# A decoder layer in four stages: stages without clearing of semaphores, the first gather moved into the routing block, the gain applied to gathered tokens, and the last sum shared by three engines

## The edit

- The semaphores are not cleared between stages. GpSimd clears those of the projection at the start of `run_mix`, and the later stage waits on the earlier one's stores.
- `run_mix` stores the normed tokens before gain and bias are applied, as soon as they are normed but in SyncE's order behind the first expert's weights. ScalarE overwrites `h` in the turn-back only once that store has landed. The first gather is issued by GpSimd at the end of `run_mix`. The first piece of embedding weights is loaded there too.
- In `run_moe` gain and bias are applied to the gathered tokens after their transposes: half by VectorE in two operations, half by ScalarE in eight. TensorE transposes the next tokens before the hidden product's transposes.
- In `run_result` ScalarE weighs both results of token tiles 1 to 3, GpSimd adds the two, and VectorE adds the sum.

```diff
@@ run_mix, SyncE, ScalarE, GpSimd
+                sp.wait_ge(keep.xbc_stored, keep.xbc_stores)
...
                 for t in range(TT):
-                    sp.wait_ge(back_out, (t + 1) * (DK // 4))
-                    sp.dma_start(scr.h1[t * P:(t + 1) * P, :], h[:, t, :]).then_inc(h_stored, 16)
-                sp.wait_ge(h_stored, 16 * TT)
+                    sp.wait_ge(normed, t + 1)
+                    sp.dma_start(scr.h1[t * P:(t + 1) * P, :], h[:, t, :]).then_inc(h_stored[t], 16)
+                pg = keep.gain[:].rearrange("p a n -> p (a n)").rearrange("p (k n) -> p k n", n=UW)
+                sp.dma_start(pg, ple_gate_w[0].rearrange("(k p) n -> p k n", p=P)[:, :, 0:UW]).then_inc(keep.emb_here, 16)
+                sp.dma_start(keep.pw[:], ple_w[0].rearrange("(k p) n -> p k n", p=P)[:, :, 0:UW]).then_inc(keep.emb_here, 16)
...
                     act.wait_ge(turned_back, u + 1)
+                    if u % (DK // 4) == 0:
+                        act.wait_ge(h_stored[t], 16)
                     act.activation(h[:, t, cols], turn[u % 4][:], ACT.Copy).then_inc(back_out, 1)
...
+                pool.wait_ge(tokens_ready, 1)
+                pool.indirect_dma_start(out=keep.xg[:], out_offset=None, in_=scr.h1.rearrange("t (h c) -> (t h) c", h=2),
+                                        in_offset=bass.IndirectOffsetOnAxis(ap=keep.slot_token[:, 0:1], axis=0),
+                                        bounds_check=2 * SEQ - 1, oob_is_err=False).then_inc(keep.x_here, 16)
@@ run_moe
+        def x_by_vector(dve, done, count):
+            own, source, gains = x_parts(0)
+            every = (P, 2, KG // 2, CAP)
+            dve.tensor_tensor(own, source, gains[0].unsqueeze(3).broadcast_to(every), ALU.mult).then_inc(x_scaled, 1)
+            dve.wait_ge(x_scaled, count)
+            dve.tensor_tensor(own, own, gains[1].unsqueeze(3).broadcast_to(every), ALU.add).then_inc(done, 1)
+
+        def x_by_scalar(act, done):
+            own, source, gains = x_parts(1)
+            for h in range(2):
+                for kk in range(KG // 2):
+                    last = act.activation(own[:, h, kk], source[:, h, kk], ACT.Identity, bias=gains[1][:, h, kk:kk + 1],
+                                          scale=gains[0][:, h, kk:kk + 1])
+            last.then_inc(done, 1)
...
                             hidden(pe, j).then_inc(gu_used, 1)
+                        pe.wait_ge(x_here, 16 * (e + 2))
+                        turn_x(pe, x_turned, free=e + 1)
                         pe.wait_ge(hid_out, 1 + e + 1)
                         pe.wait_ge(act_ready, e + 1)
                         turn_hidden(pe).then_inc(hid_turned, 1)
                         embedding(n, i)
 
-                        pe.wait_ge(x_here, 16 * (e + 2))
-                        turn_x(pe, x_turned, free=2 * e + 1)
                         pe.wait_ge(act_ready, 1 + e + 1)
...
-                pool.wait_ge(token_ready, 1)
-                pool.wait_ge(xg_cleared, 1)
-                gather(x_here)
                 with pool.Fori(0, N_EXP // 2) as n:
                     for i in range(2):
                         e = 2 * n + i
 
-                        pool.wait_ge(token_ready, 1 + e + 1)
+                        pool.wait_ge(token_ready, e + 1)
                         gather(x_here)
                         pool.wait_ge(pair_ready, e + 1)
                         pool.wait_ge(y_out_ready, DN_BANKS * (e + 2))
                         scatter(i, y_stored[i])
@@ run_result
+                for stored, count in keep.y_stored:
+                    sp.wait_ge(stored, count)
...
+            @block.gpsimd
+            def _(pool):
+                for t in range(1, TT):
+                    pool.wait_ge(weighed, 2 * t)
+                    pool.tensor_tensor(y[0][:, t, :], y[0][:, t, :], y[1][:, t, :], ALU.add).then_inc(joined, 1)
...
+                def weigh(t):
+                    for n in range(2):
+                        act.wait_ge(y_here[n][t], 16)
+                        act.activation(y[n][:, t, :], y[n][:, t, :], ACT.Copy, scale=keep.gate[:, n, t:t + 1]).then_inc(weighed, 1)
+
+                weigh(1)
                 for t in range(TT):
+                    if t + 2 < TT:
+                        weigh(t + 2)
...
                 def add(t):
+                    if t:
+                        dve.wait_ge(joined, t)
+                        dve.tensor_tensor(res[:, t, :], y[0][:, t, :], res[:, t, :], ALU.add).then_inc(summed, 1)
+                        return
@@ decoder_layer
-            clear_semaphores()
+
+            still_used = [*keep.z_stored, keep.xbc_stored, *keep.pool_loads]
+            keep.spent = [s for s in taken if all(s is not u for u in still_used)]
...
+                for s in keep.spent:
+                    nc.release_semaphore(s)
                 run_moe(nc, k, w_gate, w_up, w_down, ple_w, ple_gate_w, scr, keep)
-                clear_semaphores()
                 run_result(nc, k, ln2_g, ln2_b, scr, keep, out)
```

More of the change, by code:

```diff
@@ L179, in run_projection @@
         skip_here, skip_spread = sem("skip_here"), sem("skip_spread")
-        taps_ready, conv_step, silu_done, conv_stored, passed_act = \
-            (sem(n) for n in ("taps_ready", "conv_step", "silu_done", "conv_stored", "passed_act"))
+        taps_ready, conv_step, silu_done, conv_stored = \
+            (sem(n) for n in ("taps_ready", "conv_step", "silu_done", "conv_stored"))
         dve_step = sem("dve_step")
@@ L212, in conv_count @@
             return 2 * CONV_TAPS * (t // 2 + 1) - 1 + t % 2
+        keep.z_stored, keep.z_stores = stored, 16 * (LAST + 1 - CONV_PANELS)
+        keep.xbc_stored, keep.xbc_stores = conv_stored, 16 * (1 + CONV_PANELS)
+        keep.pool_loads = [iq_here, heads_here]
         with nc.Block() as block:
@@ L874, in run_mix @@
             sem("mv_ready"), sem("var_ready"), sem("root_ready"), sem("rstd_ready"), sem("shift_ready")
-        normed, h_stored = sem("onormed"), sem("h_stored")
+        normed, h_stored = sem("onormed"), [sem(f"h_stored{t}") for t in range(TT)]
         rw = sb("router_sb", [P, DK, N_EXP])
@@ L947, in _ @@
                     sp.dma_start(xbc[:, n * half:(n + 1) * half, :], src[:, bc + n * half:bc + (n + 1) * half, :]).then_inc(xbc_here[1 + n], 16)
+                for t in range(TT):
+                    sp.wait_ge(keep.z_stored[t], keep.z_stores)
                 sp.dma_start(z[:], scr.zT.rearrange("(i p) n -> p i n", p=P)).then_inc(z_here, 16)
@@ L962, in _ @@
                     sp.dma_start(turned_rows[n * DK:(n + 1) * DK, :], v[0].rearrange("(k c) -> k c", c=P)).then_inc(p_here, 16)
-                sp.dma_start(p_in[:], p[0, 0].rearrange("(t p) n -> p t n", p=P)).then_inc(p_here, 16)
+                    sp.dma_start(keep.x_gain[:, n], v[0].rearrange("(h p k) -> p h k", h=2, k=KG)).then_inc(p_here, 16)
                 sp.dma_start(rw[:], router_w.rearrange("(k p) n -> p k n", p=P)).then_inc(rw_here, 16)
                 sp.dma_start(rb_row[:], router_b.rearrange("(a n) -> a n", a=1)).then_inc(rw_here, 16)
-                for n in range(HALF + CH, OUT_CHUNKS):
+                for n in range(HALF + CH, HALF + CH + 2):
+                    chunk(n)
+                sp.wait_ge(x_added, TT)
+                sp.dma_start(p_in[:], p[0, 0].rearrange("(t p) n -> p t n", p=P)).then_inc(p_here, 16)
+                for n in range(HALF + CH + 2, OUT_CHUNKS):
                     chunk(n)
@@ L1116, in _ @@
                 logit_parts(TT - 1)
-                pe.wait_ge(folded_ready, 1)
+                pe.wait_ge(marked, 4)
                 for t in range(TT):
@@ L1331, in _ @@
                         normalise()
[L1332 to L1335, removed]
+                        dve.wait_ge(filled, 11)
+                        dve.tensor_scalar(half_row[:], half_row[:], float(CAP), float(4 * SEQ), ALU.is_ge, ALU.add).then_inc(marked, 1)
+                        dve.tensor_scalar(wrap[:], places[:], 0.0, float(CAP), ALU.is_lt, ALU.mult).then_inc(marked, 1)
+                        dve.wait_ge(marked, 2)
                         dve.scalar_tensor_tensor(out=places[:], in0=places[:], scalar=-float(CAP), in1=wrap[:],
[L1337 to L1338 removed]
+                                                 op0=ALU.add, op1=ALU.add).then_inc(marked, 1)
+                        dve.tensor_reduce(folded[:], k.ident[:].rearrange("p (q n) -> p n q", q=QUARTERS), AX.X, ALU.add).then_inc(marked, 1)
                     if n == HALF + 1:
@@ L1462, in _ @@
             def _(pool):
+                for s in keep.spent:
+                    pool.sem_clear(s)
                 for i, (c, g) in enumerate(ITER):
@@ L1483, in _ @@
                 iota(half_row[:], [[0, 1]], 0, 1)
+                pool.wait_ge(filled, 11)
+                for t in range(TT):
+                    pool.wait_ge(h_stored[t], 16)
+                pool.wait_ge(tokens_ready, 1)
```

(73 more changed lines are left out.)

55 lines of the change are left out of this document (23 added, 32 removed).

## The program it belongs to

```python
mix = hybrid_mixer(h, ...)
h = layer_norm(ALPHA * h + mix, ln1_g[i], ln1_b[i])
ffn = grouped_moe(h, ...)          # (silu(x @ w_gate[e]) * (x @ w_up[e])) @ w_down[e], weighed by gate
ple = jax.nn.sigmoid(h @ ple_gate_w[i]) * (p[i] @ ple_w[i])
h = layer_norm(ALPHA * h + ffn + ple, ln2_g[i], ln2_b[i])
```

## Where the time went without the edit

| what | us |
|---|---|
| time, median of 3 runs | 2068.19 (2068.08 to 2069.63) |
| the profiled execution, its own time | 2066.77 |
| its span | 2065.3 |
| TensorE busy | 1907.4 (92%) |
| VectorE busy | 581.4 (28%) |
| ScalarE busy | 470.8 (23%) |
| GpSimd busy | 109.0 (5%) |
| TensorE waiting for `gu` weights in the expert loop | 31.6 in 13 waits, longest 3.8 |
| TensorE waiting for ScalarE's copy of the hidden product | 21.6 in 31 waits, longest 0.7 |
| `turn_x` in the expert that starts at 1039.65 | starts at 1062.60, 22.95 in |

### Its profile

One profiled execution on the slowest core, in us unless ns is written; L12 is line 12 of the kernel. 1 busy time (PEld: TensorE's weight loads), 2 busy tenths in 40 slices (PEclk: granted clock), 3 DMA queues, 4 the chain that ended last, 5 costly groups with the idle time before them and its releaser, 6 DMA issues. The chain is left out here.

```text
span 2065.3 us, 23448 instructions
## 1 busy us (share of the span) xinstructions
PE 1907.4 (92%) x9103; PEld 1221.3 (59%) x9103; DVE 581.4 (28%) x1073; ACT 470.8 (23%) x770; POOL 109.0 (5%) x149
## 2 busy tenths in 40 slices
PE   7999999999999799996999998999989999999982
PEld 6777777877788677774545444454444544444440
DVE  3223335864565274754000000000000000000007
ACT  3223332223333454233111010110101101011013
POOL 0000000000000000000000000000000000000000
PEclk9999999999999999997999999999999999999995
DMA  6333333432333442536899999999999999999955
GB/s 240 102 113 112 112 112 105 149 106 88 132 132 122 176 141 72 179 116 265 366 418 417 428 417 428 427 419 427 418 427 428 417 427 418 426 428 416 427 213 244
DMA packets 113327, 568.55 MB, mean 275 GB/s; under 512 B 17876, under 2 KB 36992, under 8 KB 85632
## 3 DMA queue, kind: packets, MB, share of 16 engines
q1 hardware_dynamic: 95602, 524.91, 63.3%
q0 software_dynamic: 14864, 35.68, 4.7%
q10 hardware_dynamic: 2816, 7.37, 1.0%
HBM read 546.38 MB, written 38.83 MB: 283 GB/s over the span
## 5 line engine op out<-in xcount | busy, mean ns | idle before, releaser
L1539 PE MATMUL mbank<-gu,xT 128*64 128x512 f32 x2048 | 455.7, 602 | 32.3 <-DMA gu<-in_w_up 31.6
L1539 PEld LDWEIGHTS mbank<-gu,xT 128*64 128x64 f32 x2048 | 150.7, 139 | 332.6 <-issue 306.5
L312 PE MATMUL bank<-xhi,whi 128*128 128x512 f32 x704 | 283.6, 403 | 6.4 <-issue 5.3
L312 PE MATMUL bank<-xlo,whi 128*128 128x512 f32 x704 | 276.1, 392 | 0.0
L312 PE MATMUL bank<-xhi,wlo 128*128 128x512 f32 x704 | 275.7, 392 | 0.0
L1554 PE MATMUL mbank<-dn,hid_sb 128*64 128x512 f32 x1024 | 226.8, 595 | 0.0
L1653 PE MATMUL mbank<-gain,hT 128*128 128x256 f32 x1024 | 226.3, 379 | 0.0
L1653 PEld LDWEIGHTS mbank<-gain,hT 128*128 128x128 f32 x1024 | 192.4, 190 | 24.8
L567 DVE TENSOR_TENSOR wlo<-raw,whi 128x2048 fp32r<-128x2048 f32 x53 | 121.4, 2292 | 178.2 <-ACT whi L424 178.0
L1777 DVE TENSOR_TENSOR act_sig<-mbank,act_sig 128x256 f32<-128x256 f32 x32 | 13.6, 425 | 556.8 <-ACT act_sig L1731 556.8
L312 PEld LDWEIGHTS bank<-xhi,whi 128*128 128x128 f32 x704 | 133.1, 189 | 46.0 <-issue 19.8
(11 more groups left out here) (316 smaller groups left out, 1938.1 us busy)
## 6 DMA issues: line engine op xcount, KB each, us to landing
dn<-in_w_down SPq DMA_DIRECT2D x64, 2048.0 KB, 15.5
gu<-in_w_gate SPq DMA_DIRECT2D x64, 2048.0 KB, 17.8
gu<-in_w_up SPq DMA_DIRECT2D x64, 2048.0 KB, 22.3
raw<-in_w_in SPq DMA_DIRECT2D x52, 1024.0 KB, 5.0
raw<-in_w_out SPq DMA_DIRECT2D x16, 1024.0 KB, 5.2
gain<-in_ple_gate_w SPq DMA_DIRECT2D x8, 2048.0 KB, 16.6
fy<-scratch_yt SPq DMA_DIRECT2D x8, 1024.0 KB, 11.6
scratch_qkT<-stage POOLq DMA_DIRECT2D x16, 256.0 KB, 3.9
```

What stands on the lines that cost most here:

```text
L312: last = pe.matmul(acc[t][:], b[:, kk, cut], a[:, kt, :], start=first, stop=final)
L1539: last = pe.matmul(hid[side * CAP:(side + 1) * CAP, :], xT[:, kt, :], gu[j][:, side, kk, :], start=(kt == 0), stop=(kt == DK - 1))
```

## A guess before measuring

In the expert loop TensorE and the weight stream compete, and late gathers were to stretch the period from 32.27 to 33.75 to 34.75 us. Sum: 2068 + 45 to 65 - 7 - 2, forecast 2115 us, range 2088 to 2134.

## On the chip

The edit cost 1.5% of the run time.

The changed kernel takes 2100.2 us (median of 4 executions, 2092.61 to 2105.75), the kernel before 2068.14 us. The ratio is 1.0153, 95% interval 1.0119 to 1.0188: about 32 us slower. The profiled execution is the fastest of the four, 2092.61 us, and its span of 2091.1 us stands 25.8 us over the 2065.3 us of before.

The account below looks back on a forecast made before the run.

Parts of the forecast that it names:

- The filled 0.7 us: Expert loop: early transposes fill the 0.70 us for which TensorE waits for ScalarE's copy, taken off the 30.85 us period.
- weights set the mean distance of 32.27 us between experts: Expert loop: TensorE waits for weights, so up to about 1.4 us less TensorE time per expert buys nothing.
- TensorE will wait 3.6 to 4.6 us in each expert: Expert loop: gather lands at 17.5 or 18.5 us, transposes need it at 13.9, so the period becomes 33.75 to 34.75 us.
- its way to the other side: Expert loop: gather lands within 2 us of the hidden product's end, weights still set 32.2 us, giving 2058 us; faster 0.14.
- The term for the loop: Expert loop: 1.5 to 2.5 us over 32.27, times 30 experts, 45 to 75 us; 45 to 65 entered the sum.
- a gain of 7 us: Border before the output projection: the 9.64 us there shrink to about 2.5, gaining 7.
- the 6 us of the forecast: Border before the experts: first gather issued about 6 us earlier, eaten by ScalarE's gains (about 2 us) and the turn-back's wait.
- a gain of 0 to 3 us: Result stage: VectorE loses three of 16 passes of 2.35 us but waits for ScalarE and GpSimd, gaining about 0 to 3.

## Afterwards

### Why the prediction was right in direction and too high

**The main cause.** The kernel became slower because TensorE transposes the next expert's tokens right behind the hidden product, 13.9 us into the expert, while the gather that brings them is still issued 3 us into it, behind the scatter, and needs up to 15.3 us beside the stream of weights. TensorE stood still 16 times for 59.4 us in all. The move of the transposes made alone in the kernel before gave 2093.2 us against 2067.4. The changed kernel with them moved back, and the gain and bias moved behind them, took 2070.7 us, and with each gather issued 17 us earlier 2067.3 us. The forecast of 2115 us rested on this mechanism, and the time of 2100.2 us lies in its range of 2088 to 2134.

**Why 59.4 us of waits cost only 23.7.** Two other things changed with them. The seven stretches in which weights came late, 41.2 us in the loop before, are gone: with the experts 32.9 us apart on average instead of 32.2, no weights come late any more. And an expert without any wait takes 30.1 us instead of 30.85, 23.3 us over the loop.

**The filled 0.7 us are worth almost nothing.** The prediction said that weights set the mean distance of 32.27 us between experts and that TensorE time under it is free. That holds (31.6 of the 41.2 us above undisturbed experts are waits for weights by the trace). With the early transposes kept and each gather issued 17 us earlier, TensorE waits neither for ScalarE nor for gathers, and experts whose weights are in time take 30.09 us instead of 30.85. Yet the loop is 995.1 us instead of 997.6, and the waits for weights grow from 31.6 to 42.5 us.

**The step that failed: "TensorE will wait 3.6 to 4.6 us in each expert".** The length was right (59.4 us over 16 waits is 3.7 us), but only half of the 32 experts wait. I took the landing time of 14.5 us as fixed, though it was the median of a row whose minimum was 6.2 us, and six of the 31 gathers before landed in 6.2 to 7.0 us. When TensorE stands still it frees no weight buffers, the stream thins out (the median landing of a `w_up` load falls from 22.3 to 16.2 us), and a later gather lands in 7.3 to 8.0 us, in time. This came at once behind nine of the 16 waits; behind the other seven one more gather was late, and never three in a row. The prediction had named shorter landings as its way to the other side, for all experts; they came for half of them. The term for the loop was 45 to 65 us, and it measured 23.7 us. It was also read high: the lower half of the 45 to 75 us that it was taken from ends at 60.

**What was left out of that term.** Behind a standstill the granted clock is at 0.50, the lower of its two levels, and the work there takes longer: 1.94 + 1.06 + 7.33 us instead of 1.16 + 0.64 + 7.07 in the expert shown. From the start of the transposes to the start of the embedding's second product the 16 experts that waited take 9.6 to 11.0 us instead of 8.38, 27.9 us more in all. That closes the sum: 31 distances of 30.1 us make 933.1 us, the loop took 1021.2, and of the 88.1 us between them 59.4 are the waits and 27.9 the slower work behind them.

**The borders.** Forecast was a gain of 7 us, measured are 1.4. Without the clearing TensorE's idle time before the output projection fell from 9.64 to 6.74 us, not to 2.5: 2.9 us, the same in every run that left the clearing out. That the turn-back would wait for the stores behind 8 MB of weights was foreseen, but not its size. TensorE stood still 10.07 us, and the first gather was issued 0.94 us earlier instead of the 6 us of the forecast. With the gain's operations ahead of the first expert (a wait of 2.77 us instead of 0.69) the first hidden product starts 1.5 us earlier than before.

**The result stage.** Forecast was a gain of 0 to 3 us; it costs 6.1 us, of which the missing clearing gives back 1.8. VectorE loses three passes, but GpSimd needs 4.5 to 6.2 us for an addition that VectorE makes in 2.3, and VectorE waits 9.17 us for the first. With VectorE's passes put back the stage took 48.8 us against 55.0. The Trainium skill, page "GPSIMD Engine Reference", section "Engine selection", puts two-input elementwise work on VectorE and gives GpSimd as about half as fast; the trace has it 2.0 to 2.7 times as long.

The sum with the measured terms is 2065.3 + 23.7 - 1.4 + 3.5 = 2091.1 us, the span of the profiled execution, which was the fastest of four. The median is 7.6 us higher. The number of waits may be the reason: 16 waits went with a loop of 1021.2 us, 18 in the kernel before with the transposes alone moved with 1025.1, and 21 in the changed kernel with the old result stage with 1032.2. The other executions of the changed kernel have no trace to show it.

### What to carry to other kernels

Before a consumer is moved forward to fill a gap, look at when its input is issued and how long that takes to land beside the other traffic: here 0.7 us were to be filled, and in half of the experts the input came 3.7 us late. Move the issue forward first; it was possible 17 us earlier, since the buffer had been free since its last transposes. And where transfers are the limit, filled gaps of the compute engine come back as waits for data, so a shorter distance between undisturbed iterations is no gain by itself.

### What the runs showed of the hardware

- Gathers of one tile landed in 3.2 us at the shortest and in 15.3 us at the longest within one kernel. The gather of one and the same expert took 15.0 us before and 7.4 us after, where the stream of weights had paused. 16 of 32 were late, never more than two in a row.
- Waits of 2.2 to 4.5 us were followed by a granted clock of 0.50, and TensorE's work behind them took 1.2 to 2.7 us longer than without a wait.
- GpSimd's additions of two 128x2048 float32 tiles took 4.51 us in a stretch in which VectorE was idle, and 6.24 and 6.11 us in stretches in which it worked. VectorE's own took 2.29 us.
